# Latent and context heads in one order, turns two units behind, and the softmax's division inside the turning matmul

**Trace summary.** The page is one execution under the profiler, slowest core; times in us unless marked ns, Lnnn a source line. Parts: engine busy times, 40 slices in busy tenths (PEclk is TensorE's granted clock), DMA queues, the critical chain, the costliest instruction groups (busy, mean ns, idle before and its releaser), DMA issues.

```text
span 2697.9 us, 47439 instructions
## 1 busy us (share of the span) xinstructions
PE 2622.5 (97%) x18589; PEld 2533.7 (94%) x18589; DVE 1615.2 (60%) x2548; ACT 881.9 (33%) x1445; POOL 290.6 (11%) x248
## 2 busy tenths in 40 slices
PE   7999999999979999999999999999989999999998
PEld 6999999999948999999999999999967799999998
DVE  5797776626585878777764724426667763322335
ACT  5222122523324542211243221125346553221223
POOL 0000000300002400000030000003145530000002
PEclk9999999999999999999999999999989999999999
DMA  8464453322012445545443323224210042222223
GB/s 271 136 181 144 139 156 125 122 69 77 26 32 70 133 129 154 168 135 156 140 140 102 102 77 125 78 78 134 78 44 2 1 140 65 77 77 78 78 76 104
DMA packets 353375, 284.69 MB, mean 106 GB/s; under 512 B 30908, under 2 KB 313656, under 8 KB 353240
## 3 DMA queue, kind: packets, MB, share of 16 engines
q1 hardware_dynamic: 350616, 282.51, 34.6%
q10 hardware_dynamic: 2624, 0.33, 0.1%
HBM read 275.85 MB, written 4.98 MB: 104 GB/s over the span
## 4 chain that ended last, share of the span: by engine, by line
PE 89%; DVE 6%; issue 3%; ACT 1%; DMA 0%; DVEq 0%; SPq 0%; ACTq 0%; POOL 0%; POOLq 0%
PE ps L351 80%; PE ps L2427 1%; PE ps L2440 1%; PE ps L2417 1%; DVE w_lo L326 1%; DVE mod_acc L411 1%; PE ps L2418 1%; DVE x L802 1%; DVE step L1621 0%; DVE a_neg L2525 0%; DVE blocks L1625 0%; DVE pt L2538 0%; DVE mod_t L423 0%; PE ps L2196 0%; DMA x_tok<-in_x_sample_dram 0%
## 5 line engine op out<-in xcount | busy, mean ns | idle before, releaser
L351 PE MATMUL ps<-h_hi,w_hi 128*128 128x320 f32 x3648 | 1134.0, 311 | 5.9 <-DVE h_lo L535 4.2
L351 PE MATMUL ps<-h_hi,w_lo 128*128 128x320 f32 x3648 | 1128.1, 309 | 0.0
L351 PE MATMUL ps<-h_lo,w_hi 128*128 128x320 f32 x3648 | 1127.9, 309 | 0.0
L351 PEld LDWEIGHTS ps<-h_hi,w_hi 128*128 128x128 f32 x3648 | 685.6, 188 | 14.6 <-issue 8.9
L351 PEld LDWEIGHTS ps<-h_lo,w_hi 128*128 128x128 f32 x3648 | 685.6, 188 | 1.0 <-issue 0.5
L351 PEld LDWEIGHTS ps<-h_hi,w_lo 128*128 128x128 f32 x3648 | 685.4, 188 | 0.0
L317 ACT CAST w_hi<-w_raw 128x1024 fp32r<-128x1024 f32 x376 | 374.7, 1045 | 580.8 <-PE ps L351 553.3
L326 DVE TENSOR_TENSOR w_lo<-w_raw,w_hi 128x1024 fp32r<-128x1024 f32 x376 | 453.2, 1246 | 13.2 <-ACT w_hi L317 8.0
L351 PE MATMUL ps<-hid_hi,w_hi 128*128 128x320 f32 x1408 | 437.0, 310 | 0.0
L351 PE MATMUL ps<-hid_hi,w_lo 128*128 128x320 f32 x1408 | 435.1, 309 | 0.0
L351 PE MATMUL ps<-hid_lo,w_hi 128*128 128x320 f32 x1408 | 435.1, 309 | 0.0
(11 more groups left out here) (302 smaller groups left out, 2102.7 us busy)
## 6 DMA issues: line engine op xcount, KB each, us to landing
w_raw<-in_ffn_w_in_dram SPq DMA_DIRECT2D x176, 512.0 KB, 5.2
mod_raw<-in_mod_w_dram SPq DMA_DIRECT2D x64, 1024.0 KB, 5.2
w_raw<-in_ffn_w_out_dram SPq DMA_DIRECT2D x96, 512.0 KB, 4.4
w_raw<-in_even_w_in_dram SPq DMA_DIRECT2D x28, 512.0 KB, 4.3
w_raw<-in_ffn_w_out_dram SPq DMA_DIRECT2D x32, 384.0 KB, 5.3
mod_first<-in_mod_w_dram SPq DMA_DIRECT2D x4, 2048.0 KB, 14.7
w_raw<-in_even_w_out_dram SPq DMA_DIRECT2D x16, 512.0 KB, 4.3
w_raw<-in_odd_w_out_dram SPq DMA_DIRECT2D x16, 512.0 KB, 4.4
```

Of the source, the lines that this page charges most:

```text
L351: mm = nc.tensor.matmul(ps[:, 4 * s + 2 * n + b, 0:HALF], w[s][:, k, cols], tile_of(v, k)[:, b * HALF:(b + 1) * HALF], start=(first and k ...
```

**Old kernel.**

| what | us |
| --- | --- |
| time, median of 3 runs | 2702.73 |
| the three runs | 2701.22 to 2703.03 |
| span of the profiled execution, first to last instruction | 2697.9 |
| PE busy in the span | 2622.5 (97%) |
| DVE busy | 1615.2 (60%) |
| ACT busy | 881.9 (33%) |
| POOL busy | 290.6 (11%) |
| share of PE in the chain that ended last | 89% |

**Reference program.**

```python
def block_attention(q, k, v):
    ...
    def one_block(qi):
        s = jnp.einsum('bqhgd,bkhd->bhgqk', qi, k, preferred_element_type=jnp.float32) * scale
        p = jax.nn.softmax(s, axis=-1).astype(v.dtype)
        return jnp.einsum('bhgqk,bkhd->bqhgd', p, v)
...
    if ctx_k is None:
        o = block_attention(q, k, v)
    else:
        q, k = axial_rope(q), axial_rope(k)
        o = block_attention(q, jnp.concatenate([ctx_k, k], axis=1), jnp.concatenate([ctx_v, v], axis=1))
    return o @ w_out, k, v
```

**Modification.** The diff, cut to its core. Context and latent units stand in one list of pairs (two context pairs after four and six latent pairs of each block). PE turns a unit two steps behind, not one; both chunks of the values product are issued together. POOL no longer multiplies the probabilities; it writes the 128x128 unit matrix times the reciprocals, and the turn is an ordinary fp32 matmul of the probabilities with that matrix. The cached keys are loaded and turned during the input projection, the last two rotary tiles are handled inside the attention, the eviction of the last projected group goes from DVE to ACT, a small exponential is run ahead of the stage, and a weight split is moved behind the attention.

```diff
         def sp_odd(sp):
+            sp.wait_ge(mod_ready, MOD_ALL)
+            sp.dma_start(ck[:, :, :], ins["cache_k"][0, 0]).then_inc(od_in, 16)
+            sp.dma_start(vals[:, TT, :].rearrange("p (h d) -> p h d", h=KVH), ins["cache_v"][0, 0]).then_inc(od_in, 16)
...
         def pe_odd_2a(pe):
             pe_set_sums(pe, 0, 4)
             pe_set_sums(pe, 1, 5)
+            pe_cached_turn(pe)
 
         def pe_odd_2b(pe):
+            pe.wait_ge(cached, 4)
             pe_set_spread(pe, 0)
...
-            pe_swap(pe, 8)
-            pe.wait_ge(vo_out, TT)
-            pe_swap(pe, 9)
...
             act_set_squares(act, 1)
+            act_cached_high(act)
...
-            act_split(act, g0 + 7, 1)
+            nc.scalar.activation(exp_first[:, :], eps[:, :], ACT.Exp)
+            act.wait_ge(group_mm, g0 + 6)
+            act.wait_ge(group_out, g0 + 5)
+            nc.scalar.copy(proj[:, V0:V0 + 2, :].rearrange("p t (b n) -> p (t b) n", b=2), ps[:, 4:8, 0:HALF]).then_inc(group_out, 1)
+
+        def act_values_out(act):
...
             dve_set_rec(dve, 4)
-            dve_take_group(dve, g0 + 5, 1, ODD_TILES[5][0])
             dve_set_scale(dve, 4)
-            for v in range(8, 10):
-                dve_sin(dve, v)
...
-        UNITS = TT * AH
+        PAIRS = []
+        GROUP_ORDER = []
+        for n in range(1, TT):
+            PAIRS += [(n, 0, 0), (n, 0, 1), (n, 1, 0), (n, 1, 1), (0, n - 1, 0), (n, 2, 0), (n, 2, 1), (0, n - 1, 1), (n, 3, 0), (n, 3, 1)]
+            GROUP_ORDER += [(n, 0), (n, 1), (0, n - 1), (n, 2), (n, 3)]
+        UNITS = 2 * len(PAIRS)
...
             def scores(u):
-                if u % 4 == 0:
-                    pe.wait_ge(q_low, u // 4 + 1)
+                n, kv, half = PAIRS[u // 2]
+                g = GROUP_ORDER.index((n, kv))
+                if u == units_of(g)[0]:
+                    pe.wait_ge(q_low, g + 1)
                 after(pe, at_p, u - 1)
-                h = u % AH
+                q = q_st[:, 4 * kv + 2 * half + u % 2, :] if n else q_ctx[:, 2 * half + u % 2, :]
                 o = 2 * (u % 2) * 512
-                pieces = ((o, 0, P),) if u < AH else ((o, P, P + HALF), (o + 512, P + HALF, P + T))
+                pieces = ((o, P, P + HALF), (o + 512, P + HALF, P + T)) if n else ((o, 0, P),)
                 for c, k0, k1 in pieces:
-                    nc.tensor.matmul(psf[:, c:c + k1 - k0], q_st[:, h, :], keys_a[:, h // 4, k0:k1], start=True, stop=False)
-                    mm = nc.tensor.matmul(psf[:, c:c + k1 - k0], q_st[:, h, :], keys_b[:, h // 4, k0:k1], start=False, stop=True)
+                    nc.tensor.matmul(psf[:, c:c + k1 - k0], q, keys_a[:, kv, k0:k1], start=True, stop=False)
+                    mm = nc.tensor.matmul(psf[:, c:c + k1 - k0], q, keys_b[:, kv, k0:k1], start=False, stop=True)
                 mm.then_inc(at_s, 1)
 
             def turn(u):
                 pe.wait_ge(at_norm, u + 1)
                 after(pe, at_ta, u)
-                after(pe, at_td, u - AH)
-                for i in range(1 if u < AH else 5):
+                after(pe, at_td, latents_before(u))
+                for i in range(1 if is_ctx(u) else 5):
                     o = 4 * 512 + (i * P if i < 3 else 512 + (i - 3) * P)
-                    mm = nc.tensor.transpose(psf[:, o:o + P], pr[u % 4][:, i * P:(i + 1) * P], ident[:, :])
+                    mm = nc.tensor.matmul(psf[:, o:o + P], pr[u % 4][:, i * P:(i + 1) * P], inv[u % 4][:, :], start=True, stop=True)
                 mm.then_inc(at_t, 1)
 
-            def values(p, chunks):
-                n, kv = p // 8, (p % 8) // 2
-                last = 0 if n == 0 else 4
+            def values(p):
+                n, kv, half = PAIRS[p]
+                chunks = range(5 if n else 1)
                 pe.wait_ge(at_ta, 2 * p + 2)
-                after(pe, at_td, 2 * p + 2 - AH)
-                if p % 4 == 0 and n:
-                    pe.wait_ge(at_lo, 2 * (n - 1) + (p % 8) // 4 + 1)
-                o = 6 * 512 + (p % 8) * P
+                after(pe, at_td, latents_before(2 * p + 2))
+                if p % 4 == 0:
+                    after(pe, at_lo, p // 4 - 1)
+                o = (6 + (p // 4) % 2) * 512 + (p % 4) * P
                 for i in chunks:
                     for s in range(2):
                         mm = nc.tensor.matmul(psf[64 * s:64 * s + HD, o:o + P], vals[:, (i + 1 if n else 0), kv * HD:(kv + 1) * HD],
-                                              pt[2 * (p % 2) + s][:, i, :], start=(i == 0), stop=(i == last))
-                if chunks[-1] == last:
-                    mm.then_inc(at_o, 1)
+                                              pt[2 * (p % 2) + s][:, i, :], start=(i == 0), stop=(i == chunks[-1]))
+                mm.then_inc(at_o, 1)
 
             pe.wait_ge(kd_in, 128)
             pe.wait_ge(tn_out, OUT0 + 10)
             for u in range(2):
                 scores(u)
-            pe.wait_ge(rope_sin, 10)
-            for u in range(UNITS + 3):
-                if u == 4:
-                    pe_cached_turn(pe)
-                if u + 2 == AH:
-                    pe.wait_ge(cached, 4)
-                if u + 2 < UNITS:
-                    scores(u + 2)
-                if 0 <= u - 1 < UNITS:
-                    turn(u - 1)
-                p = (u - 3) // 2 if u % 2 else (u - 4) // 2
-                if p < 0:
-                    continue
-                if u % 2:
-                    values(p, (0,) if p < 8 else (0, 1, 2))
-                elif p >= 8:
-                    values(p, (3, 4))
+            pe_swap(pe, 8)
+            pe.wait_ge(vo_out, TT)
+            pe_swap(pe, 9)
+            for i in range(UNITS + 3):
+                if i % 2 == 0:
+                    if i + 2 < UNITS:
+                        scores(i + 2)
+                    if 0 <= i - 2 < UNITS:
+                        turn(i - 2)
+                    if i == 4:
+                        pe.wait_ge(rope_sin, 10)
+                    if i >= 4:
+                        values((i - 4) // 2)
+                else:
+                    if 0 <= i - 2 < UNITS:
+                        turn(i - 2)
+                    if i + 2 < UNITS:
+                        scores(i + 2)
 
...
+            stage(0)
+            act_values_out(act)
+            for u in range(2):
+                exps(u)
+            stage(1)
+            for i in range(UNITS + 4):
+                if 0 <= i - 2 < UNITS:
+                    evict(i - 2)
+                if i + 2 < UNITS:
+                    exps(i + 2)
+                if i % 4 == 1 and i // 4 + 2 < len(GROUP_ORDER):
+                    stage(i // 4 + 2)
+                if i % 8 == 3 and i >= 11:
+                    output((i - 11) // 8)
+            act_split(act, GROUPS["odd_out"] + 1, 1)
...
-            for g in range(2):
-                stage(g)
+                for (tiles, cols), src in out_pieces(k):
+                    lo = nc.vector.tensor_tensor(h_lo[:, tiles, cols], src, h_hi[:, tiles, cols].bitcast(F32), ALU.subtract)
+                lo.then_inc(at_lo, 1)
+
+            stage(0)
             for u in range(2):
                 maxima(u)
-            for u in range(UNITS + 4):
-                if u == 3:
-                    dve_cached_twice(dve)
-                if u == 6:
-                    dve_cached_low(dve)
-                if u < UNITS:
-                    recip(u)
-                if 0 <= u - 2 < UNITS:
-                    evict(u - 2)
-                if u + 2 < UNITS:
-                    maxima(u + 2)
-                if u % 4 == 1 and u // 4 + 2 < TT * KVH:
-                    stage(u // 4 + 2)
-                if u % 8 == 3 and u >= 11:
-                    output((u - 11) // 8)
+            dve_sin(dve, 8)
+            recip(0)
+            for i in range(UNITS + 4):
+                if i % 2 and 0 <= i - 2 < UNITS:
+                    evict(i - 2)
+                if i + 2 < UNITS:
+                    maxima(i + 2)
+                if i % 2 == 0 and 0 <= i - 2 < UNITS:
+                    evict(i - 2)
+                if i + 1 < UNITS:
+                    recip(i + 1)
+                if i == 0:
+                    stage(1)
+                if i == 1:
+                    dve_sin(dve, 9)
+                if i % 4 == 1 and i // 4 + 2 < len(GROUP_ORDER):
+                    stage(i // 4 + 2)
+                if i % 8 == 3 and i >= 11:
+                    output((i - 11) // 8)
...
         def pool_attention(pool):
             for u in range(UNITS):
                 pool.wait_ge(at_rec, u + 1)
-                w = P if u < AH else T
-                v = pr[u % 4][:, 0:w]
-                nc.gpsimd.tensor_tensor(v, v, a_rec[:, u % AH:u % AH + 1].to_broadcast([P, w]), ALU.mult).then_inc(at_norm, 1)
+                after(pool, at_t, u - 3)
+                nc.gpsimd.tensor_tensor(inv[u % 4][:, :], ident[:, :], a_rec[:, u % AH:u % AH + 1].to_broadcast([P, P]), ALU.mult
```

(146 more changed lines are left out.)

**Effect.** The kernel now needs 2.1% more time.

The changed kernel takes 2758.35 us (median; 2757.32 to 2762.56) against 2702.08 us for the kernel before in the same comparison: a ratio of 1.0213, 95% interval 1.02 to 1.0225, so 56.3 us slower. The span of its profiled execution is 2755.6 us against 2697.9.

A forecast was written before the change was run, and what follows sets the result against it. The prediction took PE to bound the latent pairs; latent and context pairs, filling, draining and bubbles summed to 174 to 182 us against 168.4, less 2 us for the earlier start, giving 2710 us, 2701 to 2718 in 8 of 10 cases.

The forecast's parts named there:

- the sign: Whole kernel: slower by over 0.2%, chance 0.60; within 0.2% 0.25; faster by over 0.2% 0.15.
- the dear turn: Latent part of the attention: five full fp32 matmuls replace five transposes, 0.67 to 1.11 us; a pair gains 0.88 us.
- a latent pair: Attention, two latent units: estimated at 4.85 to 5.0 us against 4.24, so 155 to 160 us for 32.
- mixed pairs a few bubbles: Attention, mixed pairs: they cost a few bubbles, with no size of their own given.
- the wait for the turned blocks: Latent pairs on PE: this wait, 0.41 us in the pair read, goes.
- now bound by PE: Latent pairs of the attention: PE sets their time, 155 to 160 us for 32 pairs.
- two context pairs at 1.3 to 1.9: Context part of the attention: each pair costs PE 1.3 to 1.9 us, 10 to 15 us for eight.
- Filling and draining: Ends of the attention: filling, the last two swaps and draining cost about 6 us.
- The earlier start: Start of the attention: about 2 us earlier, with fewer DVE tasks before the first scores and the exponential prepared.
- GpSimd's shorter task: POOL in the attention: 128 columns, not 640, frees an engine that was no bound, unless PE waited for its latency.

**Why the prediction was right on the sign and wrong on the size.**

**The main cause of the 56 us is the place of two small jobs in ScalarE's queue.** In the changed kernel ScalarE runs the exponentials two units ahead and does the staging of the next queries and the copy of the outputs' high halves behind them. (A unit is one head's attention for 128 queries; a turn is the transposing of its probabilities on PE; staging splits the next queries into a high part on ScalarE and a low part on VectorE.) In the kernel before the staging also stood behind an exponential, but one whose maximum had been made two steps earlier. The exponential of the changed kernel waits for the newest maximum; VectorE, which has just made this maximum, next needs the staged queries or the high halves, and waits for them 37.8 us in all (in the kernel before such waits do not show in its list of waits). PSUM has one place for a turned unit, so PE cannot turn the next before VectorE has copied the last out, and VectorE's copy stands behind its wait: PE waited 26.7 us for these copies, in 22 waits of up to 2.7 us. With the two jobs moved ahead of the exponential and nothing else changed, the kernel took 2724.81 us instead of 2758.35: 33.5 us back, and PE's wait for the copies 4.4 us. VectorE's own new order has a share in the path, since every second step puts a maximum ahead of the copy; moving the copy forward there was not tried.

**The second cause is the dear turn, and this was foreseen.** The prediction priced a turn of one latent unit by fp32 matmuls at 1.11 us against 0.67; the trace has 1.14 and 1.21. It put a latent pair at 4.85 to 5.0 us; a pair without a gap takes 4.84. The kernel before with the new turn alone took 2731.07 us, 29.5 us more than the 2701.55 beside it, with PE busy 149.56 of 150 us.

**The sum of the two.** Turn alone 29.5 us, ScalarE's order 33.5 us, together 63; the measured loss is 56.3. What remains, about -6 us, is what the rest of the change is worth beside dear turns: 2724.81 us with ScalarE's order mended against 2731.07 us for the old order with the same turns. That is small: the 95% intervals of these two overlap, though the single runs do not. One thing the new order did away with is seen in the kernel before: its 16 context units stood together, and the granted clock over them (1990.45 to 2011 us) was 0.50. With the old transposes put back and ScalarE's order mended the kernel took 2718.05 us, still 16.5 us above the kernel before, so with cheap turns the rest of the change costs time. The parts also depend on what else is in the kernel. Taking the dear turn out gives 14.7 us in the changed kernel and 6.8 us with ScalarE's order mended, not 29.5. Mending ScalarE's order gives 33.5 us with dear turns and 25.6 with cheap ones. So in the changed kernel ScalarE's order is worth more than the turn, whichever of the two is taken out first, but there is no one split. With the turn alone taken out PE is busy 26.2 us less in the stage and stands still 11.9 us more.

**The step that failed** is "mixed pairs a few bubbles", and with it that the wait for the turned blocks "goes" and the latent pairs are "now bound by PE". That wait did not go: PE stood 26.7 us for VectorE's copies, where it had stood 6.4 in the kernel before. The prediction added up PE's work and had no term for the other engines' queues. Its terms add up to 171 to 181 us and its sum says 174 to 182, so the bubbles were given 1 to 3 us. In the trace the stage took 226.1 us and PE stood still for 48.2 us, against 15.1 before. A look at VectorE's busy time, 121 us in a stage of 168, would not have warned: in the traces VectorE idles while the staging waits for ScalarE, 1.49 us in one such gap, and the maximum and the copy that stand behind the staging run only after it, one by one. (The Trainium skill, "PSUM — Partial Sum Buffer", section "Engine vs sequencer instructions", calls the queues of ScalarE, VectorE and GpSimd strict FIFO, that is, first in, first out. The trace agrees: in that gap PE was through with the next unit's scores at 2093.58 us, and VectorE took their maximum at 2095.08, only behind the late staging.) The diff showed it: the same loop of ScalarE that now runs the exponential of unit i + 2 has the staging after it. A round of 16 latent and 4 context units shows the size. In the changed kernel the chain of waits repeats itself after two rounds (start us, length us, what):

```profile
2059.30 2.97 issue
...
2169.29 2.97 issue
```

Two rounds take 109.99 us, 55.0 each; the prediction's prices give 41.4 to 43.8 us (eight latent pairs at 4.85 to 5.0, two context pairs at 1.3 to 1.9). With ScalarE's order mended the same kind of place in the chain, a context turn, comes back after one round:

```profile
2119.71 0.22 PE ps L2464 x2
...
2164.86 0.22 PE ps L2464 x2
```

That is 45.2 us. So 9.8 us of a round were ScalarE's order and 1.4 to 3.8 us other bubbles. These others count too: 2724.81 us, with the order mended, is still above the forecast range of 2701 to 2718. The sign came out as forecast for a cause that is real, the dear turn; the larger cause was not in the sum.

**Filling and draining** were put at 6 us. Taken as what four rounds leave over, they come to 6 us in the changed kernel (226.1 us less four times 55.0), as forecast. With ScalarE's order mended the stage runs from the first low half of queries at 1986.47 us to 2179.97 us, 193.5 us; four rounds of 45.15 are 180.6, which leaves 12.9 us. So the remainder changes with the order of the queues, and for the same reason the whole kernel got back 33.5 us and not four times 9.8. Part of the 12.9 us is seen in that run's chain:

```profile
1988.35 0.27 PE ps L2454
1988.61 0.27 PE ps L2455
```

A score matmul of 320 columns takes 0.27 us there, against 0.15 us later in the stage. The granted clock from 1987.6 to 1989.9 us was 0.50, the lower of its two levels (1.2 of 2.4 GHz), after PE had stood 1.99 us waiting for the first queries. In the changed kernel the same matmuls, after the same wait of 1.99 us, ran at 1.00, so the wait alone does not decide it; what does stays open.

**The earlier start** came as forecast. From the last projection matmul to the first staged low half the kernel before takes 5.7 us (1982.19 to 1987.87 us) and the changed one 3.6 us (1984.35 to 1987.95 us). It is small beside the rest.

**GpSimd's shorter task** was forecast to bring nothing by itself: its busy time in the stage fell from 90.1 to 37.5 us, and it waited the rest for VectorE's reciprocals. No run shows what it is worth alone, since it came with the dear turn in every run. It may have spared VectorE something: with the long task and the old transposes put back, and ScalarE's order mended, an instruction of VectorE's staging took 810 ns on average instead of 420.

**What to carry to other kernels.**

When a software pipeline is made deeper on one engine, write down for each engine what stands behind the new wait in its queue: a short job that another engine needs at once belongs ahead of an instruction that waits for the newest data. A busy share says nothing about that. A sum of the bound engine's work is a lower limit, and it is a forecast only if every queue was walked through for a full round. A transpose that is made to do arithmetic as an fp32 matmul is not free: here it took 1.14 to 1.21 us for five blocks instead of 0.63 to 0.67, on the engine that had the least room.

**What the runs showed of the hardware.**

VectorE and GpSimd held each other up. In the run with the old transposes put back and ScalarE's staging and output copies moved ahead, the staging, two instructions with two operands in SBUF, met GpSimd's multiplication (timeline):

```profile
2086.59 1.81 DVE L2562 SCALAR_TENSOR_TENSOR q_ctx<-proj,q_ctx 64x256 fp32r<-64x256 f32 x2
2086.64 1.49 POOL L2617 TENSOR_TENSOR tmp_b<-tmp_b,a_rec 128x640 f32<-128x640 f32 x1 [1.42 <-DVE a_rec L2574]
```

The pair of instructions takes 0.85 us elsewhere in the traces and the multiplication 1.25 us. The lengths fit, in the main, one taking its turn after the other: VectorE's first until about 2087.0, GpSimd's until 2088.13, VectorE's second until 2088.40. One strictly after the other would take 2.10 us (0.85 and 1.25); the rows span 1.81, so some 0.3 us overlapped. The Trainium skill, "SBUF — State Buffer", section "SBUF: two separate sides", says that a VectorE instruction with two SBUF inputs and a GpSimd instruction reading SBUF share a pair of ports by an exclusive lock, and that the other "fully blocks"; these rows agree up to those 0.3 us. The changed kernel itself, where GpSimd works on 128 columns only, shows 0.85 us for the pair.

The granted clock fell to the lower level inside the stage in that same run, after PE had waited 1.73 us for a copy; the view of windows there, and two turns of PE, the first running into that window, the second 10.7 us later:

```profile
2079.20:2081.90 2.70, 2.70 (x12) 2.70 (x13) 0.99 (x2) 0.55 (x3) 1.24 (x1) 0.50 0.00 0
```
```profile
2079.06 1.29 PE L2464 MATMUL ps<-ident,tmp_a 128*128 128x128 f32 x5 [1.73 <-DVE pt L2581]
...
2089.75 0.74 PE L2464 MATMUL ps<-ident,tmp_a 128*128 128x128 f32 x5 [1.74 <-DVE pt L2581]
```

PE is busy all of these 2.7 us at 0.50 of its clock, the lower of the two levels (1.2 of 2.4 GHz), and the five transposes take 1.29 us. After a wait of 1.74 us the later turn takes 0.74 us, at a granted clock of 1.00 (2087 to 2094 us). So a stretch after a wait of PE can cost more than the wait itself, but a wait of this length does not bring the clock down each time.
